# A conformer block on eight cores: the second block's GLU in two chunks of 512 tokens, side work moved, the last tile in quarters

**Profiler page.** One profiled execution on the slowest core, in us unless ns is written; L12 is line 12 of the kernel. 1 busy time (PEld: TensorE's weight loads), 2 busy tenths in 40 slices (PEclk: granted clock), 3 DMA queues, 4 the chain that ended last, 5 costly groups with the idle time before them and its releaser, 6 DMA issues.

```text
span 1152.3 us, 18934 instructions; the slowest of 8 cores (1146.9 to 1152.3 us)
## 1 busy us (share of the span) xinstructions
PE 1092.9 (95%) x6516; PEld 568.6 (49%) x6516; DVE 668.3 (58%) x1136; ACT 412.9 (36%) x708; POOL 176.2 (15%) x159
## 2 busy tenths in 40 slices
PE   1689999999999999999999999989999999999996
PEld 1366776444446667644444444434444444444443
DVE  4538766945643267587787767776122682220576
ACT  2335445842342234584344643335200043430000
POOL 4004011011001010111321021210330000004200
PEclk9999999999999999999999999999999999999999
DMA  9999999979779763497886677756965399755712
GB/s 186 180 139 129 146 144 128 198 160 145 93 99 167 109 118 46 62 182 152 137 152 110 139 138 136 142 99 131 228 89 74 55 177 245 109 74 80 103 63 84
DMA packets 171453, 148.36 MB, mean 129 GB/s; under 512 B 54960, under 2 KB 159808, under 8 KB 171104
## 3 DMA queue, kind: packets, MB, share of 16 engines
q0 software_dynamic: 106736, 87.73, 56.0%
q1 hardware_dynamic: 64624, 59.43, 20.5%
HBM read 203.22 MB, written 16.79 MB: 191 GB/s over the span
## 4 chain that ended last, share of the span: by engine, by line
PE 71%; DVE 12%; ACT 6%; issue 5%; DMA 4%; POOL 1%; DVEq 0%; SPq 0%; ACTq 0%; POOLq 0%
PE bank L161 70%; DMA wb<-w_in 4%; DVE slot L500 3%; ACT nb L1109 2%; DVE cbuf L1101 2%; DVE x L515 1%; DVE x L696 1%; DVE x L517 1%; ACT L1227 1%; DMA bstage<-bc 1%; DVE h2T L603 1%; ACT sg L1227 1%; ACT sg L1181 1%; DVE tb L1240 0%; DVE fT L1282 0%
## 5 line engine op out<-in xcount | busy, mean ns | idle before, releaser
L161 PE MATMUL bank<-hT,wb 128*128 128x512 bf16 (+4 forms) x2112 | 386.4, 336 | 2.5 <-ACT sg L1181 1.7
L161 PEld LDWEIGHTS bank<-hT,wb 128*128 128x128 bf16 x2112 | 203.2, 98 | 158.9 <-issue 12.8
L161 PE MATMUL bank<-h2T,wb 128*128 128x512 bf16 x1024 | 223.5, 379 | 5.1 <-DVE x L696 5.1
L161 PE MATMUL bank<-wb,fT 128*128 128x512 bf16 x960 | 208.7, 379 | 0.0
L161 PEld LDWEIGHTS bank<-h2T,wb 128*128 128x128 bf16 x1024 | 99.8, 98 | 126.3 <-issue 7.1
L161 PEld LDWEIGHTS bank<-wb,fT 128*128 128x128 bf16 x960 | 93.9, 98 | 113.3
L1280 ACT ACTIVATE rr<-bank,pvec 128x512 bf16<-128x512 f32 x128 | 85.1, 683 | 109.5 <-PE bank L161 106.3
L1282 DVE TENSOR_TENSOR fT<-rr 128x512 bf16<-128x512 bf16 x128 | 64.6, 525 | 91.1 <-ACT rr L1280 91.1
L505 ACT ACTIVATE slot<-slot,eps 128x1 f32<-128x1 f32 (+1 forms) x65 | 18.2, 292 | 274.5 <-DVE slot L502 261.0
L1300 DVE TENSOR_TENSOR gt<-bank,g2b 128x512 f32<-128x512 f32 x32 | 21.9, 683 | 119.2 <-PE bank L161 119.2
L138 POOL DMA_DIRECT2D wb<-w_in x40 | 36.7, 948 | 303.5 <-PE bank L161 303.3
(11 more groups left out here) (118 smaller groups left out, 1119.6 us busy)
## 6 DMA issues: line engine op xcount, KB each, us to landing
wb<-w_in POOLq DMA_DIRECT2D x16, 1024.0 KB, 13.4
wb<-w_up POOLq DMA_DIRECT2D x16, 1024.0 KB, 13.9
wb<-w_down POOLq DMA_DIRECT2D x15, 1024.0 KB, 10.8
wada<-w_ada POOLq DMA_DIRECT2D x12, 1024.0 KB, 19.9
wb<-w_in POOLq DMA_DIRECT2D x24, 512.0 KB, 10.8
xt<-xs SPq DMA_DIRECT2D x16, 512.0 KB, 9.1
x<-xs SPq DMA_DIRECT2D x16, 512.0 KB, 5.7
x1d<-x SPq DMA_DIRECT2D x16, 512.0 KB, 4.2
```

The lines of the kernel that those rows point to most:

```text
L161: inst = pe.h.matmul(out, lhsT, rhs, start=self.first, stop=last)
```

**Timings so far.**

| what | value |
|---|---|
| median of three runs | 1155.52 us |
| the profiled execution, its own time | 1153.36 us |
| its span (slowest core) | 1152.3 us, cores 1146.9 to 1152.3 |
| TensorE matmul busy | 1092.9 us (95%) |
| VectorE busy | 668.3 us (58%) |
| ScalarE busy | 412.9 us (36%) |
| GpSimd busy | 176.2 us (15%) |
| granted TensorE clock, core 7 | 0.997 |
| share of the last chain: PE, DVE, ACT | 71%, 12%, 6% |

**Task.**

```python
h = _layernorm(x) * (1.0 + scale1) + shift1                 # scale, shift, gate from c @ w_ada
z = h @ w_in + b_in                                         # 1024 -> 7 * 1024
a_val, a_gate, b_gb, b_gc, b_x, g_a, g_b = split(z)
u = a_val * sigmoid(a_gate)                                 # GLU
u = causal_depthwise_conv(u, conv_a_w) + conv_a_b           # 31 taps
u = silu(_layernorm(u, ln_a_g, ln_a_b))
y_a = u @ w_a_out + b_a_out
v = b_gb * causal_depthwise_conv(b_gc * b_x, conv_b_w)      # 3 taps
y_b = v @ w_b_out
merged = sigmoid(g_a) * y_a + sigmoid(g_b) * y_b
out = merged @ w_o + b_o
x = _layernorm(ALPHA * x + (1.0 + gate1) * out, ln1_g, ln1_b)
h = _layernorm(x) * (1.0 + scale2) + shift2
f = square(relu(h @ w_up + b_up))                           # 1024 -> 4096
out = f @ w_down + b_down
x = _layernorm(ALPHA * x + (1.0 + gate2) * out, ln2_g, ln2_b)
```

**Patch.** Five things. (1) In block 1, GLU runs over two chunks of four tiles, `CG`, in place of three; block 0 and x·C keep `CH`. (2) The first two convolution weight tiles are built during the second half of GLU instead of after it; gate work of the second sub-layer (`ada_gate`, `ada_rows`, `ada_spread`) is emitted at steps 9, 10 and 13 of the sixteen of block 1's GLU, before at 14, 16 and 20 of twenty-four. (3) In block 0 the normalisation of tiles 7 and 8 of the list (the last two) is emitted before the third half instead of after the fourth. (4) Modulation is done in two parts at two steps, three of the eight slices by VectorE and five by ScalarE (before five and three); the third phase's plan has other steps and lags. (5) In the last tile the second half of the columns is done as two quarters of 256, each with its own bank, residual and statistics.

```diff
-    def modulate_tiles(hT, r_hT, t0, t1, sc, sh, rm):
-        for kc in range(KC):
+    def modulate_tiles(hT, r_hT, t0, t1, sc, sh, rm, part=None):
+        for kc in (range(KC) if part is None else ((5, 0, 6, 1, 2), (7, 3, 4))[part]):
...
-            if kc < 5:
+            if kc >= 5:
                 dve.op(lambda e: e.tensor_scalar(view, view, ...
...
         P1["trans"](5)
+        ln0_part(7, 9)
         half(2, 0, *w4)
         P1["trans"](6)
         scale(1)
         half(3, 0, *w4)
-        ln0_part(7, 9)
         half(0, 1, *w4)
         P1["trans"](7)
...
+        CG = CH if b == 0 else [(0, 4), (4, 8)]
...
-            for c in range(3):
+            for c in range(len(CG)):
                 for jj in range(4):
                     j = 4 * g + jj
-                    pair(u, r_u, j, c, wg, rg, wv, rv, jj, AF.Sigmoid, 8, 0)
+                    pair(u, r_u, j, c, wg, rg, wv, rv, jj, AF.Sigmoid, 8, 0, CG)
...
+                    k_ = n_ - (20 if b == 0 else 12)
+                    if k_ in (0, 2):
+                        build_wt(k_ // 2)
...
-        build_wt(0)
-        build_wt(1)
...
-        elif n == 14:
+        elif n == 9:
             ada_gate(1)
-        elif n == 16:
+        elif n == 10:
             ada_rows(1)
-        elif n == 20:
+        elif n == 13:
             ada_spread(1)
             scaled_bias(5120, bdb, g2b, r_g2, OFF_TMP + 6144)
...
-            plan.add(min(9 * g + 14, 30), pp["mod"], g)
+            for part in range(2):
+                plan.add(min(9 * g + 14, 30) + part, pp["mod"], 2 * g + part)
...
-        p3_plan(pp, 2, 3, (1, 2, 4, 5, 7), 4)
+        p3_plan(pp, 2, 3, (1, 2, 4, 5, 7), 3, 1)
...
-            n = first + step * t
+            n = first + int(step * t)
...
-                plan.add(n + lag, pp[key], t)
+                plan.add(n + lag + (1 if key == "trans" and t >= 6 else 0) * late, pp[key], t)
             if t % 2 == 1 and t < 6:
-                plan.add(n + lags[4] + mlag, pp["mod"], t // 2)
+                for part in range(2):
+                    plan.add(n + lags[4] + mlag + part, pp["mod"], t - 1 + part)
...
-    p3_plan(H2[1], 4, 6, (2, 4, 7, 9, 13), 9)
+    p3_plan(H2[1], 2, 6.5, (2, 4, 7, 9, 11), 12, 0)
```

The last tile, in `down` (the loop over tiles leaves it out; its first half of the columns was done before):

```diff
+            t = NT - 1
+            e2(t - 1)
+            e3(t - 1)
...
+            for h in range(2):
+                bk, o_ = (t, 0)[h], 512 + h * 256
+                grp = PEGroup(pe, bank_res[bk])
+                for q_ in range(4):
+                    wd, rd = tl[q_][0], tl[q_][1]
+                    for kc in range(KC):
+                        fc = q_ * 8 + kc
+                        grp.mm(bank_ap[bk][:, 0:256], fT[:, fc, t * 128:(t + 1) * 128], wd[:, kc, h * 256:(h + 1) * 256],
+                               [r_fT[fc][t // 4]] + rd, last=(fc == FC - 1))
+                os_ = slice(o_, o_ + 256)
+                dve.op(lambda e: e.tensor_tensor(gt[h][:, 0:256], bank_ap[bk][:, 0:256], g2b[:, os_], ALU.mult),
+                       reads=[bank_res[bk], r_g2], writes=[r_gt[h]])
+                dve.op(lambda e: e.tensor_tensor(x1[t][:, os_], gt[h][:, 0:256], x1[t][:, os_], ALU.add), reads=[r_gt[h], rh[1]], writes=[rh[1]])
+                dve.op(lambda e: e.bn_stats(st3[:, 1 + h, :], x1[t][:, os_]), reads=[rh[1], sl["res"]], writes=[sl["res"]])
+            dve.op(lambda e: e.bn_aggr(sl["mv"], st3), reads=[sl["res"]], writes=[sl["res"]])
+            ln_sqrt(128, sl, eps2_t)
+            ln_recip(128, sl, nmr=False)
+            for h in range(2):
+                hs = slice(h * 512, (h + 1) * 512)
+                ln_affine_dve(x1[t][:, hs], 128, sl, rh[h], bc[:, hs], bc[:, 1024 + h * 512:1536 + h * 512])
+                out_events.append(sp.dma(drows(y, b, t)[:, hs], x1[t][:, hs], own("yh%d" % h), reads=[rh[h]]))
```

More of the change, by code:

```diff
@@ L661, in trans, with mod @@
             transpose_evac(xn[i % nxn], npart, r_xn[i % nxn], hT, r_hT[ri], dv, None if raw else (SC1, SH1, r_mod1), n_dve)
-        def mod(g):
-            modulate_tiles(hT, r_hT[1:], 3 * g, min(3 * g + 3, NT), SC1, SH1, r_mod1)
+        def mod(gp):
+            g, part = divmod(gp, 2)
+            modulate_tiles(hT, r_hT[1:], 3 * g, min(3 * g + 3, NT), SC1, SH1, r_mod1, part)
         return dict(hT=hT, r_hT=r_hT, load=load, stats=stats, root=root, norm=norm, trans=trans, mod=mod, n=len(tiles))
@@ L725, in trans, with mod @@
             dma_transpose(h2T[:, :, t * 128:(t + 1) * 128], h2n[t % 2], own("tr2_%d" % (t % 2)), [r_h2n[t % 2]], r_h2T[t])
-        def mod(i):
-            modulate_tiles(h2T, r_h2T, 2 * i, 2 * i + 2, SC2, SH2, r_mod2)
+        def mod(ip):
+            i, part = divmod(ip, 2)
+            modulate_tiles(h2T, r_h2T, 2 * i, 2 * i + 2, SC2, SH2, r_mod2, part)
         return dict(h2T=h2T, r_h2T=r_h2T, load=load, bias=bias, proj=proj, root1=root1, ln1=ln1, root2=root2, ln0=ln0, trans=trans, mod=mod, nx1=nx1)
@@ L907, in hbank @@
             return ap if b > 0 else grp4(ap)
+        CG = CH if b == 0 else [(0, 4), (4, 8)]
         u = sb(OFF_U, [128, KC, TW], BF16, "u")
-        r_u = [[newres("u%d_%d" % (j, c), OFF_U + (j * TW + CH[c][0] * PW) * 2, (CH[c][1] - CH[c][0]) * PW * 2) for c in range(3)] for j in range(8)]
+        r_u = [[newres("u%d_%d" % (j, c), OFF_U + (j * TW + CG[c][0] * PW) * 2, (CG[c][1] - CG[c][0]) * PW * 2) for c in range(len(CG))] for j in range(8)]
         ur, r_ur = None, None
@@ L920, in mask_halo, with pair @@
             dve.op(lambda e: e.tensor_scalar(hv, hv, mask_col, None, ALU.mult), reads=[rt, r_pvec], writes=[rt])
-        def pair(dst, r_dst, j, c, wa, ra, wb, rb, jj, func, ca, cb):
-            r0_, r1_ = CH[c]
+        def pair(dst, r_dst, j, c, wa, ra, wb, rb, jj, func, ca, cb, chunks=CH):
+            r0_, r1_ = chunks[c]
             if b == 0:
@@ L969, in put_halo, with build_wt @@
                    reads=[r_halo[i]], writes=[x_ for y_ in rt for x_ in y_])
+        wt2, r_wt2 = [], []
+        def build_wt(q):
+            if q < 2:
+                wt2.append(sb(OFF_WT + q * 5120, [128, 4, LAGS, 128], BF16, "wt"))
+                r_wt2.append(newres("wt%d" % q, OFF_WT + q * 5120, 5120))
+            t = wt2[q % 2]
+            tab = wtab[:, q * 20:(q + 1) * 20, :].unsqueeze(2).broadcast_to([128, 20, GC, R])
+            msk = cmask[:, 0:128].rearrange("p (c q) -> p c q", q=R).unsqueeze(1).broadcast_to([128, 20, GC, R])
+            dve.op(lambda e: e.tensor_tensor(t.rearrange("p a m (c q) -> p (a m) c q", q=R), tab, msk, ALU.mult),
+                   reads=[r_wtab, r_cmask], writes=[r_wt2[q % 2]])
         def relay(j, c):
             jb = j // 2
-            dma_group(pool if b == 0 and jb >= 2 else sp, [(ur[GC * r:GC * (r + 1), jb], u[:, 2 * jb:2 * jb + 2, r * PW:(r + 1) * PW]) for r in range(*CH[c])],
+            dma_group(pool if b == 0 and jb >= 2 else sp, [(ur[GC * r:GC * (r + 1), jb], u[:, 2 * jb:2 * jb + 2, r * PW:(r + 1) * PW]) for r in range(*CG[c])],
                       own(("urp%d_%d" if b == 0 and jb >= 2 else "ur%d_%d") % (jb, c)), reads=[r_u[2 * jb][c], r_u[2 * jb + 1][c]], writes=[r_ur[jb][c]])
@@ L998, in token_mix @@
                 ur = sb(OFF_UR, [128, 4, 8, 2, PW], BF16, "ur")
-                r_ur = [new_group(fw, ["ur%d_%d" % (jb, c) for c in range(3)], OFF_UR + jb * 16 * PW * 2, OFF_UR + (jb + 1) * 16 * PW * 2) for jb in range(4)]
+                r_ur = [new_group(fw, ["ur%d_%d" % (jb, c) for c in range(len(CG))], OFF_UR + jb * 16 * PW * 2, OFF_UR + (jb + 1) * 16 * PW * 2) for jb in range(4)]
             wg, rg, ig = ws_get()
             wv, rv, iv = ws_get()
-            for c in range(3):
+            for c in range(len(CG)):
                 for jj in range(4):
                     j = 4 * g + jj
-                    pair(u, r_u, j, c, wg, rg, wv, rv, jj, AF.Sigmoid, 8, 0)
+                    pair(u, r_u, j, c, wg, rg, wv, rv, jj, AF.Sigmoid, 8, 0, CG)
                     if j % 2 == 1:
@@ L1020, in token_mix @@
         r_cb = [newres("cb%d" % q, OFF_CB + q * 2048, 2048) for q in range(16)]
-        wt2 = [sb(OFF_WT + i * 5120, [128, 4, LAGS, 128], BF16, "wt") for i in range(2)]
-        r_wt2 = [newres("wt%d" % i, OFF_WT + i * 5120, 5120) for i in range(2)]
         cbf = [sb(OFF_TMP + 6144 + i * 1024, [128, 512], BF16, "cbf") for i in range(4)]
@@ L1037, in flush_stats @@
                 del pend[0:2]
[L1039 to L1044, removed]
         def conv_chunk(q):
@@ L1358, in down @@
         for t in range(NT):
+            if last and t == NT - 1:
+                break
             for q_ in range(4 - nq):
@@ L1377, in down @@
         if last:
-            e2(NT - 1, True)
+            t = NT - 1
+            e2(t - 1)
+            e3(t - 1)
+            q4 = sb(OFF_TQ + 3584, [128, 24], F32, "q4")
+            st3 = q4[:, 0:18].rearrange("p (a b) -> p a b", a=3)
+            sl = dict(mv=q4[:, 18:20], sd=q4[:, 20:21], res=newres("q4", OFF_TQ + 3584, 96))
+            rh = [newres("x1h%d" % h, offs[t] + h * 2048, 2048) for h in range(2)]
```

(9 more changed lines are left out.)

**Outcome.** Change in run time: -0.58%.

The changed kernel takes 1149.03 us (median; before, on the same chip, 1156.18 us). The ratio is 0.9942, 95% interval 0.9932 to 0.9952: 6.7 us less, between 5.5 and 7.9.

What follows compares the result with a forecast made beforehand. The prediction took TensorE to bound the kernel, busy 1092.9 of 1152.3 us. Its terms, 0.5 + 1 + 0.8 + 2 + 2.5 + 0.5, gave 7.3 us, taken as 6.5: 1149.0 us, range 1145.0 to 1153.5.

Steps and rivals of the forecast that it cites:

- the largest term: Block 0's up projection: about half of the 5.1 us TensorE waits behind the evictions at L696 goes, 2.5 us.
- two terms, 2 and 2.5: Block 1's merge and block 0's up projection: 2 us less waiting behind h2n, 2.5 us less behind the evictions at L696.
- Waits behind the evictions of the output projection: TensorE's 5.1 us behind L696, from VectorE's side work during the up projection; about half relieved, 2.5 us.
- Waits behind the normalised tile h2n: TensorE's 2.6 us behind h2n; about 2 us go, not all, since in block 1 the lag is shorter than before.
- the extra step: Block 0: one more step between normalised tile and transpose, given as reason for about 2 of 2.6 us behind h2n.
- Steps and modulation: Up projection: steps of 6.5 instead of 6 and three modulation slices instead of five on VectorE together relieve 2.5 us.
- The chunks: Block 1's GLU: larger chunks make matmuls slightly cheaper per column, about 0.5 us over 131,072 columns.
- prices of 3.41 and 3.37 ns: GLU matmul time per column, with 384 and 256 columns against 512; the basis for about 0.5 us.
- The first stage: Normalising the last two tiles earlier shortens the longer transpose wait behind the reciprocal at L509 by 1 of 1.9 us.
- Convolution weights: Building them inside GLU takes away a TensorE wait of 0.8 us.
- The tail: After the last matmul: last eviction and two operations behind it halved, preceding tile's LayerNorm still ahead on VectorE; about 0.5 us.
- waits that new orders make: Allowance for new waits across the kernel: the sum of 7.3 us was taken as 6.5 us.

**Why the prediction was right, and which of its terms were not.**

The forecast was 1149.0 us, 6.5 us less; measured are 1149.03 us and 6.7 us (5.5 to 7.9). That TensorE bounds the kernel and only its waits count was right, and the largest term was put in the right place. The total is right; several of its terms are not, and that their errors nearly cancel is luck.

**The main cause** is the side work. The kernel before with only the new modulation and the new steps of the third phase took 1150.34 us against 1155.31, ratio 0.9957 (0.9943 to 0.9970), 5.0 of the 6.7 us; the forecast had given this part 4.5 us in two terms, 2 and 2.5. On a core at full clock it shortened block 1's merge from 140.02 to 137.94 us and block 0's up projection from 145.38 to 141.84.

**Waits behind the evictions of the output projection: forecast to shrink by 2.5 of 5.1 us; all 5.1 went.** These 5.1 us are those of cores at full clock. On three of the other four before, the granted clock fell right behind the first of the three waits, the other two did not come, and the up projection took 143.4 us in place of 145.4. Before, VectorE had in its queue, ahead of such an eviction, modulation, two LayerNorm passes and statistics of another tile. The timeline of VectorE before, core 1 (start us, length us, instruction):

```profile
777.67 2.16 DVE L603 TENSOR_SCALAR h2T<-h2T,modT 128x256 bf16<-128x256 bf16 x5
...
780.01 1.28 DVE L515 SCALAR_TENSOR_TENSOR x<-x,slot,bc 128x1024 f32<-128x1024 f32 x1
781.40 1.28 DVE L517 SCALAR_TENSOR_TENSOR x<-x,slot,bc 128x1024 f32<-128x1024 f32 x1
782.78 1.49 DVE L500 BATCH_NORM_STATS2 slot<-x 128x6 f32<-128x512 f32 x2
...
785.16 1.48 DVE L696 TENSOR_TENSOR x<-bank,x 128x512 f32<-128x512 f32 x2
```

Seven and a half microseconds pass from the first modulation slice to the eviction, and TensorE waits for the bank (the third of the waits, 1.2 us). The Trainium skill states in "PSUM — Partial Sum Buffer", section "Engine vs sequencer instructions", that the queues of ScalarE, VectorE and GpSimd are strict first-in, first-out; the trace agrees, the eviction at 785.16 runs behind all that was emitted before it.

**Waits behind the normalised tile h2n (input of the transposes): forecast to shrink by 2 of 2.6 us; they shrank by 0.3.** In block 0 the 1.9 us went, as forecast, though the extra step named as the reason was worth about 0.5 us only: with that step taken back the merge took 138.4 in place of 137.9 us, at the same total time (ratio 0.9943). Two of eight cores before also lost 1.8 us more here, 141.8 us for the merge, as the granted clock fell behind this wait; with the change none did. In block 1 the new steps and lags made a wait of 0.6 us one of 2.3: with them put back it is 0.6 us again on all cores. Their LayerNorm is now emitted two steps before the transpose, in place of four. The forecast saw that the lag was shorter, but read it as a smaller gain, where it was a loss. The timeline of VectorE and then of ScalarE after, core 0, shows what the transpose waits for:

```profile
777.54 1.48 DVE L697 TENSOR_TENSOR x<-bank,x 128x512 f32<-128x512 f32 x2
779.12 1.49 DVE L500 BATCH_NORM_STATS2 slot<-x 128x6 f32<-128x512 f32 x2
...
782.33 0.15 DVE L509 RECIPROCAL slot<-slot 128x1 f32<-128x1 f32 x1
...
782.96 1.24 ACT L718 ACTIVATE h2n<-x,slot 128x1024 bf16<-128x1024 f32 x1 [1.07 <-DVE slot L511]
```

The reciprocal of the seventh tile runs after the last tile's evictions and statistics; h2n ends at 784.2, and TensorE's transpose begins at 784.35.

**Steps and modulation, named together as the reason: each alone moves waits, and their shares stay open.** Of the 5.1 us behind the evictions, 0.7 us stand with the new steps and the old modulation, and 2.4 us with the old steps and the new modulation. In the up stage the new steps with the old modulation took 147.1 us at a granted clock of 0.99, with 4.1 us behind the transpose, and the kernel lost the whole gain (ratio to before 1.0009, from two executions). The old steps with the new modulation took 145.3 us, as much as both old ones (145.4), and both new ones 142.8. But in 145.3 us there are 2.4 us of waiting for the last evictions that the shifted bank order of the two-chunk GLU exposes (next paragraph), and in 145.4 us there are none. With the old bank order the new modulation alone would take an estimated 142.95 us (145.31 - 2.36), so it may carry most of the gain in this stage; no run shows it.

**The chunks: forecast to give 0.5 us; 0.3 us in GLU, and nothing in the time.** The forecast's prices of 3.41 and 3.37 ns are for a column through eight matmuls, of which this GLU has 16,384 and not 131,072; by its own rows the term is 0.6 us. GLU went from 60.2 to 59.9 us on a core without other waits; with the old chunks put back the kernel took the same (ratio to before 0.9945 against 0.9942). The Trainium skill gives, in "TensorE: Matmul & The Clock Gate", section "Wait — 56ns, not 53.3ns?", the spacing of warm matmuls as N / 2.4 GHz plus about 2.5 ns; by that the 128 matmuls saved are worth an estimated 0.32 us, and the trace agrees (60.19 - 59.87). But the GLU now draws 32 times in place of 48 from a rotation of six PSUM banks, so the last group of the up projection lands in the bank that the down projection needs first. That cost 1.04 us of waiting, which the forecast did not look for; with the old chunks, and with only the side work changed, this wait is not there.

**The first stage: forecast to give 1 us, nothing shown in the time.** The kernel before with only the early normalisation took 1.0012 (1.0000 to 1.0024) of the time, although TensorE's wait of 1.9 us at the reciprocal is gone from its trace on all cores. In the profiled execution six cores gained; on the two that came to be the slowest TensorE waited 1.9 and 2.2 us a little later, before bias matmuls of one column, and the granted clock fell behind that wait. In the changed kernel, too, the wait at the reciprocal is gone and that at the bias matmuls longer, 1.7 us in the mean of the cores against 1.1. The forecast did not look for this second wait; what it is for stays open.

**Convolution weights: forecast to give 0.8 us, gave 1.2 us** at full clock: the second part of block 0's GLU went from 32.49 to 31.31 us. Where the clock fell, on five cores before and six after, it is less: in the mean of the eight cores 33.3 to 32.8 us. This part was not run by itself, but a wait of 0.7 to 1.0 us for the weights stands on all cores of the kernel with only the side work, which builds them as before, and on none of the changed kernel.

**The tail: forecast to give 0.5 us, gave 0.36 us** (8.72 to 8.36 us after the last matmul), less 0.08 us for the narrower matmuls. The preceding tile's LayerNorm does stand ahead of the first quarter on VectorE, as forecast, and the gain hangs on it: with the extra step of block 0's transposes taken back, VectorE stood idle 0.46 us before that tile's statistics, for a reason that stays open, and the tail took 8.7 us again, on all cores.

With what was measured the terms add up to 5.1 + 0.3 + 0.3 + 1.2 + 0.3 less 1.0 for the bank rotation, 6.2 us, beside 6.7 in the time. The forecast had taken 0.8 us off its sum for waits that new orders make; the 2.3 us behind h2n and the 1.0 us behind the bank are such waits, larger than allowed for, and what the evictions gave beyond the forecast paid for them. The 6.2 us are of cores at full clock and leave out what the clock took or gave on the others, and 0.3 to 0.8 us of waits in block 1's GLU that four of eight cores had before and none has after. So that it comes near the 6.7 us is no proof of it either.

**What to carry to other kernels.**

When side work is planned by steps, follow one bank and one tile through every in-order queue, and ask what is emitted ahead of each eviction: plan the move of a load between engines and the move of its step together, since here each alone only moved the wait. An experiment that puts one part back also keeps what the other parts brought along: here the shifted bank order hid what the lighter modulation may give. A change in how many buffers a stage draws from a rotation shifts every later user; look at the seams where a stage starts with a fixed buffer. A sum that comes out right is no proof of its terms: here one was half of what was gained and another six times too large.

**What the runs showed of the hardware that was not expected.**

In the kernel with only the side work changed, the same up stage took 141.84 us on core 0 at a granted clock of 1.00 and 143.52 us on core 1:

```profile
664.27:807.79 143.52, 140.98 (x659) 64.02 (x657) 103.81 (x187) 69.63 (x118) 24.23 (x16) 0.99 0.74 142
```

On core 1 the granted clock fell to the lower level, 1.2 GHz, for a part of the stage (0.50 in the line below), right behind the wait of 2.5 us for h2n that both cores had; the difference is 1.7 us.

```profile
787.00:788.00 1.00, 1.00 (x4) 0.30 (x3) 0.90 (x3) 0.76 (x3) 0.00 (x0) 0.50 0.06 16
```

So a wait of this size can cost more than itself, on some cores (four of eight here) and not on others. It need not: in the kernel before, the clock fell on four cores behind a wait of 2.3 us in this stage. Three of them were 2.0 us faster than the cores at full clock (143.4 against 145.4 us): the slower TensorE met none of the later waits, 3.4 us together on a core at full clock. The fourth met two of them and part of the third, and took 145.9 us. Here the low clock cost only what TensorE would not have waited anyway. No run shows why it strikes one core and not another.
